# Attention scores of a two-layer trunk: 64-row four-pass matmuls replaced by stacked 128-row and 64-row rounded matmuls

## Chip, cores and metric

The kernel runs on one core of one Trainium2 chip. The metric is device time in microseconds (us) for one execution of the whole program: the median of three runs is 4472.39 us (4468.75 to 4473.05). One more execution was taken with the hardware profiler, and every row below comes from it.

## What is computed

A trunk of two layers over 2048 tokens of width 1024. Layer 0 mixes tokens with an mLSTM, layer 1 with dilated attention; each is followed by a mixture of experts. The change touches the attention alone. One K and one V set is projected from the residual stream after layer 0, the query in layer 1, and both q and k are rotated by position. There are three groups of eight heads of 64 columns, with (window, dilation) = (128, 1), (512, 4) and (2048, 16). In each group a query sees 128 keys back at its dilation, and itself:

```python
qb, kw = to_blocks(q), with_prev(to_blocks(k))      # blocks of 128 of every dilation-th token, and the block ahead
sc = jnp.einsum('brnqhe,brnkhe->brnhqk', qb, kw) * (dh ** -0.5)
sc = jnp.where(valid, sc, -jnp.inf)                  # band of 128 keys
pr = jnp.exp(sc - max(sc)); o = pr @ vw / sum(pr)
```

## The kernel before

The program is a row of phases with a barrier between them; each phase writes out, engine by engine, the order of its instructions, and semaphores tie the engines together. Three kinds of phase matter here.

**Phases pk and pq** (`project`, lines 1951 to 2269) project and rotate k and q in 16 tiles of 128 tokens. Per tile TensorE multiplies three banks of 512 columns, each by 24 rounded matmuls (F32R, a float32 read at reduced precision; the weights and the rows are already split into a high and a low part, and three of the four products are summed). VectorE multiplies by sine and cosine (`rotate`, lines 2230 to 2242), GpSimd adds (`rope_sums`), TensorE turns the result (`roped_transposes`, into the PSUM tiles `rt`), ScalarE copies it to the single buffer `rT` (`turned`, line 2161) after it has waited for the store of the tile before, and SyncE stores it to `kT` or `qT` (`store_roped`, line 2047). `skewed` (lines 86 to 103) runs the stages of an engine in the order of its list, each a fixed number of tiles ahead or behind. Phase pk also finishes layer 0: VectorE normalises the rows (lines 1821 to 1838), and SyncE's list for a tile begins with a load that waits for the normalised rows and ends with `store_roped`.

**Phase at** (`attention`, lines 2272 to 2498) takes 12 head pairs, four of each dilation in turn, in 8 groups of two blocks: 96 groups, 32 of each dilation. A pair's q, k and v are loaded whole into one of two buffers, with the two heads of a pair in rows 0 to 63 and 64 to 127 of q and k. A group has four score matmuls (`scores`, line 2398), one for each block and head, in float32, over 64 rows, with 256 keys where there is a block ahead and 128 where there is none. At dilation 1 the first group of a pair, at dilation 4 every second group has one block of each; at dilation 16 no block has one ahead. q and k are read at a step of the dilation, 4 or 64 bytes apart or 16. Then VectorE masks (line 2480), ScalarE takes the exponential, TensorE turns the weights (`turn`, line 2412) and multiplies by v (`weigh`, line 2425). TensorE's order is scores of group n+2, turn of n+1, weigh of n.

**Line numbers** of the rows are those of the kernel before. In row names the phase stands ahead (`at_bs` is the score tile, `at_bt` the turned weights, `at_bo` the output, `pk_rT` the turned k). PE is TensorE, PEld its weight loads, DVE VectorE, ACT ScalarE, POOL GpSimd, SP SyncE. A float32 matmul of this kernel is two load and matmul records in the trace, a rounded one a single record of each.

Of the kernel before, what the change touches and what calls it, by code (L numbers as in the profile page):

```python
# [1950 lines left out]
def project(nc, d, which, fw):  # L1951
# [12 lines left out]
    with Phase(nc, f"p{which}") as ph:  # L1964
# [30 lines left out]
        out_dram = {"vo": "vo", "k": "kT", "v": "v", "q": "qT"}[which]  # L1995
# [16 lines left out]
        with nc.Block() as block:  # L2012
            @block.sync
            def _(sp):
# [64 lines left out]
                for j in range(1 if roped_out else 2):  # L2079
                    sp.wait_ge(st[j], 16 * NT if roped_out else 16 * NT // 2)  # L2080

            @block.tensor
            def _(pe):
# [38 lines left out]
            def _(act):  # L2122
# [67 lines left out]
            def _(dve):  # L2190
# [52 lines left out]

                combining = cb.vector_stages(dve) if fused else []
                stages = combining[:1] + [(split, 1), (rest_of_weights, 1)] if fused else [(split, 1), (rest_of_weights, 1)]
                if roped_out:
                    stages += [(lambda c, j: rotate(c, j, 0), 0)] + combining[1:2] + [(lambda c, j: rotate(c, j, 1), 0), (lambda c, j: rotate(c, j, 2), 0)]
# [24 lines left out]
def attention(nc, d, mw):  # L2272
# [51 lines left out]
    def loads(hpi):  # L2324

        return sum(2 + PIECES[h // HP] for h in range(hpi % 2, hpi + 1, 2))
# [5 lines left out]
    with Phase(nc, "at") as ph:  # L2332
        ident = ph.sb("ident", [P, P])
        band = ph.sb("band", [P, 2 * P])
        q = ph.sb("q", [P, 2, S])
        k = ph.sb("k", [P, 2, S])
# [9 lines left out]
        in_sem, stored = ([ph.sem(f"{n}{j}") for j in range(2)] for n in ("in", "stored"))  # L2346

        with nc.Block() as block:
            @block.sync
            def _(sp):  # L2350
                sp.dma_start(ident[:, :], d["consts"][:, C_ID:C_ID + P]).then_inc(c_in, 16)
                sp.dma_start(band[:, :], d["consts"][:, C_BAND:C_BAND + 2 * P]).then_inc(c_in, 16)

                def load(hpi):
# [3 lines left out]
                    sp.dma_start(q[:, par, :], d["qT"][g * HP + hp]).then_inc(in_sem[par], 16)  # L2358
                    sp.dma_start(k[:, par, :], d["kT"][g * HP + hp]).then_inc(in_sem[par], 16)
# [26 lines left out]
            def _(pe):  # L2386
                pe.wait_ge(c_in, 32)

                def scores(x):
                    if x.jj == 0:  # L2390
# [3 lines left out]
                    for jb, hh in ((0, 0), (0, 1), (1, 0), (1, 1)):  # L2394
                        t0, dil = x.t0[jb], x.dil
                        rows = slice(hh * DH, (hh + 1) * DH)
# [6 lines left out]
                def turn(x):  # L2403
# [4 lines left out]
                    for jb, hh in x.units:  # L2408
                        pe.wait_ge(p_ready, 4 * x.n + 2 * hh + jb + 1)
                        for half in range(2 if x.prev[jb] else 1):  # L2410
                            s = x.slots[jb, hh, half]
                            ins = nc.tensor.transpose(bt[s // 4][:, s % 4, :], pr[:, x.n % 2, 2 * hh + jb, half * P:(half + 1) * P], ident[:, :])
# [88 lines left out]
def trunk(nc, d):  # L2501
# [35 lines left out]
    "kT": ((G * HP, P, S), F32), "qT": ((G * HP, P, S), F32), "cs": ((P, NT * DH), F32), "v": ((S, G * BH * VW), F32), "o": ((G, S, HP * OW), F32),  # L2537
# [26 lines left out]
```

## Time and profile before

| | |
|---|---|
| median of three runs | 4472.39 us |
| the profiled execution | 4467.35 us |
| its span, first to last instruction | 4465.5 us |
| mean granted TensorE clock | 0.922 of full speed |
| phase pk, first to last of its products (line 2105) | 2055.4 to 2374.4 us |
| phase pq, likewise | 2713.9 to 2997.9 us |
| phase at, first DMA to last product with v | 3012.0 to 3368.1 us |

The profiled execution lies 5 us under the median, and what is worked out from its rows is added to its own time first. The span holds every phase in turn, so that a phase that takes longer moves all behind it. A row of an engine's order of time (timeline) merges neighbours of one line: its start, the time from the first start to the last end, the number of instructions in it. Loads and matmuls of TensorE are pipelined, so that these times overlap by the pipeline's depth.

### The profile page before, as it was taken

Reading aid. Unit: us, or ns where it says so; the run is one execution under the profiler, and the core shown is the slowest. Engines: PE = TensorE matmul, PEld = TensorE weight load, DVE = VectorE, ACT = ScalarE, POOL = GpSimd, SP = SyncE. Lnnn points to the kernel's source line nnn. Section 1 sums busy time; section 2 is a strip of 40 time slices with the busy share of each in tenths; the row PEclk is TensorE's granted clock in tenths of the full one; section 3 lists DMA queues with packets and bytes.
Section 4 is the critical chain, followed back from the end, with each engine's and each line's share of the span. In section 5 each row is a group of like instructions: output and inputs, shape, how many; then the busy total and the mean of one; then the engine's idle time right before and its main releaser. Section 6 shows DMA issues by size and latency. Waiting matters only on the chain. (4 is left out here: it accounts for less than half of the span.)

```text
span 4465.5 us, 53701 instructions
## 1 busy us (share of the span) xinstructions
PE 3870.9 (87%) x17436; PEld 2851.2 (64%) x17436; DVE 2155.0 (48%) x4720; ACT 1407.4 (32%) x2975; POOL 537.9 (12%) x469
## 2 busy tenths in 40 slices
PE   6899795979949999994996998989996949999990
PEld 2788674868835655653885776877885735655550
DVE  6000213865545555555763333224435845555557
ACT  1222202632213333331222113226565513333334
POOL 0111000110001111103540002321000001111103
PEclk9999896989959999997998999999998959999995
DMA  8322311643229999995555443225454429999988
GB/s 316 113 94 85 132 57 56 219 148 115 75 94 388 387 390 391 388 338 196 184 162 178 166 148 111 71 61 176 135 154 166 135 96 391 387 391 388 389 333 315
DMA packets 637044, 951.05 MB, mean 213 GB/s; under 512 B 41741, under 2 KB 499357, under 8 KB 615645
## 3 DMA queue, kind: packets, MB, share of 16 engines
q1 hardware_dynamic: 581902, 772.84, 50.1%
q0 software_dynamic: 27360, 99.63, 5.8%
q10 hardware_dynamic: 27648, 76.89, 4.4%
q8 instruction: 72, 1.18, 0.1%
q14 instruction: 62, 0.51, 0.0%
HBM read 746.62 MB, written 202.65 MB: 213 GB/s over the span
## 5 line engine op out<-in xcount | busy, mean ns | idle before, releaser
L1516 PE MATMUL ex_gu<-ex_wgu,ex_hT 128*128 128x512 f32 x2016 | 911.1, 595 | 10.3 <-DMA ex_wgu<-in_moe_w_up_dram 6.7
L1516 PEld LDWEIGHTS ex_gu<-ex_wgu,ex_hT 128*128 128x128 f32 x2016 | 375.2, 191 | 387.0 <-issue 377.0
L1643 DVE TENSOR_TENSOR ex_wds<-ex_wd,ex_wds 128x2048 fp32r<-128x2048 f32 x126 | 288.8, 2292 | 247.5 <-ACT ex_wds L1576 247.5
L1534 PE MATMUL ex_acc<-ex_wds,ex_aT 128*128 128x512 f32 x1512 | 384.8, 403 | 7.7 <-DVE ex_aT L1639 7.7
L2105 PE MATMUL pvo_mm<-pvo_ws,pvo_hT 128*128 128x512 f32 x1536 | 358.2, 394 | 17.5 <-POOL pvo_hT L2254 17.5
L2105 PEld LDWEIGHTS pvo_mm<-pvo_ws,pvo_hT 128*128 128x128 f32 x1536 | 290.6, 190 | 78.9 <-POOL pvo_hT L2254 18.3
L1534 PEld LDWEIGHTS ex_acc<-ex_wds,ex_aT 128*128 128x128 f32 x1512 | 277.6, 190 | 65.2 <-DVE ex_aT L1639 8.1
L991 PE MATMUL am_acc<-am_ws,am_yT 128*128 128x512 f32 x1152 | 295.3, 412 | 19.0 <-issue 19.0
L1591 ACT ACTIVATE ex_sg<-ex_gu 128x256 f32<-128x256 f32 x126 | 48.3, 383 | 833.2 <-PE ex_gu L1516 833.2
L2105 PE MATMUL pk_mm<-pk_ws,pk_hT 128*128 128x512 f32 x1152 | 275.6, 398 | 27.6 <-DVE pk_part L2242 16.8
L2105 PE MATMUL pv_mm<-pv_ws,pv_hT 128*128 128x512 f32 x1152 | 269.9, 395 | 18.0 <-DVE pv_hT L2227 18.0
L2105 PE MATMUL pq_mm<-pq_ws,pq_hT 128*128 128x512 f32 x1152 | 268.4, 394 | 19.5 <-POOL pq_hT L2254 19.5
L2105 PEld LDWEIGHTS pv_mm<-pv_ws,pv_hT 128*128 128x128 f32 x1152 | 217.9, 190 | 74.0 <-issue 18.4
L991 PEld LDWEIGHTS am_acc<-am_ws,am_yT 128*128 128x128 f32 x1152 | 220.4, 196 | 69.8 <-issue 20.4
L2105 PEld LDWEIGHTS pk_mm<-pk_ws,pk_hT 128*128 128x128 f32 x1152 | 217.5, 191 | 73.6 <-issue 17.2
L1484 POOL COPY ex_tokb<-ex_tok 128x1 int32 (+1 forms) x126 | 22.9, 182 | 1994.7 <-PE ex_tp L1505 1034.7
L2105 PEld LDWEIGHTS pq_mm<-pq_ws,pq_hT 128*128 128x128 f32 x1152 | 217.2, 190 | 65.1 <-issue 20.2
L1569 ACT ACTIVATE ex_hT<-ex_tp,ex_cols 128x128 f32<-128x128 f32 x504 | 189.4, 457 | 168.0 <-issue 116.4
L1576 ACT ACTIVATE ex_wds<-ex_wd 128x2048 fp32r<-128x2048 f32 x126 | 242.1, 1922 | 0.0
L2480 DVE CUSTOM_DVE_ANT_0 at_pr<-at_bs,at_band 128x256 f32<-128x256 f32 (+1 forms) x384 | 117.9, 362 | 212.8 <-PE at_bs L2398 212.6
L1651 DVE TENSOR_TENSOR ex_a<-ex_sg,ex_gu 128x256 f32<-128x256 f32 x126 | 53.2, 422 | 335.9 <-ACT ex_sg L1591 335.9
L392 PE MATMUL pqk_mm<-pqk_hT,pqk_ws 128*128 128x512 f32 x768 | 180.0, 396 | 24.8 <-DVE pqk_hT L457 24.8
(329 smaller groups left out, 5593.9 us busy)
## 6 DMA issues: line engine op xcount, KB each, us to landing
ex_wgu<-in_moe_w_gate_dram SPq DMA_DIRECT2D x126, 1024.0 KB, 9.0
ex_wgu<-in_moe_w_up_dram SPq DMA_DIRECT2D x126, 1024.0 KB, 12.3
ex_wd<-in_moe_w_down_dram SPq DMA_DIRECT2D x126, 1024.0 KB
ybuf_scratch<-ex_y ACTq DMA_DIRECT2D x126, 512.0 KB
mod_w<-in_ada_w_dram SPq DMA_DIRECT2D x12, 2048.0 KB
pv_m_w<-in_ada_w_dram SPq DMA_DIRECT2D x16, 1536.0 KB, 7.6
vo_scratch<-pvo_vo SPq DMA_DIRECT2D x16, 1024.0 KB, 3.9
x_scratch<-am_x SPq DMA_DIRECT2D x32, 512.0 KB, 3.1
```

Of the source, the lines that this page charges most:

```text
L392: ins = nc.tensor.matmul(out_bank, ws[:, b, k, cols], hT[:, j, a, k, :], start=(k == 0 and n == 0), stop=(k == KD - 1 and n == 2))
L991: ins = nc.tensor.matmul(acc[j][half][:, :], yT[:, j, a, k, :], ws[:, b, k, half * CH:(half + 1) * CH], start=(k == 0 and n == 0), stop=(k ...
L1484: nc.gpsimd.tensor_copy(tokb[:, j:j + 1], tok[:, ds(b, 1)])
L1516: ins = nc.tensor.matmul(gu[j][:, :, :], hT[:, j, k, :], wgu[:, jw, k, :, :], start=(k == 0), stop=(k == KD - 1))
L1534: ins = nc.tensor.matmul(acc[half][:, :], aT[:, hi_a, k, :], wds[:, j, hi_w, k, half * CH:(half + 1) * CH], start=(k == 0 and n == 0), sto ...
L1569: ins = nc.scalar.activation(hT[:, j, k, :], tp[0][:, k, :], ACT.Identity, bias=cols[:, 0, k:k + 1], scale=cols[:, 1, k:k + 1])
L1576: nc.scalar.activation(wds[:, j, 0, :, :], wd[:, j, :, :], ACT.Copy).then_inc(whi_ready, 1)
L1591: nc.scalar.activation(sg[:, :], gu[j][:, 0, :], ACT.Silu).then_inc(sg_ready, 1)
L1643: nc.vector.tensor_tensor(wds[:, j, 1, :, :], wd[:, j, :, :], wds[:, j, 0, :, :], ALU.subtract).then_inc(wlo_ready, 1)
L1651: nc.vector.tensor_tensor(a[:, :], sg[:, :], gu[j][:, 1, :], ALU.mult).then_inc(a_ready, 1)
L2105: ins = nc.tensor.matmul(mm[g][:, :], hT[:, j, a, k, :], ws[:, b, k, g * CH:(g + 1) * CH], start=(k == 0 and n == 0), stop=(k == KD - 1 an ...
L2480: nc.vector.tensor_tensor_reduce(out=pr[:, x.n % 2, 2 * hh + jb, 0:n], in0=bs[x.n % 2][hh][:, jb, 0:n], in1=band[:, 2 * P - n:2 * P], scal ...
```

## The change

- `rT` doubles to two parts, rounded. ScalarE writes the high part (rounded) as it did; VectorE, in a new stage `turned_lo` between `rotate` of banks 1 and 2, subtracts it from the turned PSUM tile and writes the low part, three instructions of 128x512 for a tile. `store_roped` waits for these and stores both parts, to `khi` and `klo` or `qhi` and `qlo`. The next `roped_transposes` waits for the low part too.
- In attention q holds both parts of one head over the 128 rows (high and low), once for each head of the pair; `kh` holds the high part of k twice over the rows; `kl` holds the low parts of both heads. A score block is two rounded matmuls into one PSUM range: stacked q against doubled `kh` over 128 rows, then the high part of q against `kl` over the head's 64 rows. Low times low is left out.
- A pair's loads of q and k grow from two DMAs and 2 MB to nine and 5 MB, eight of them into 64 rows each. The first pair's first four blocks, and their part of v, are loaded ahead of all else, the constants and the rest behind them.

```diff
@@ project
-            rT = ph.sb("rT", [P, G, 4, P])
+            rT = ph.sb("rT", [P, 2, G, 4, P], F32R)
                 def store_roped(c, j):
-                    sp.wait_ge(rT_ready, G * c + G)
+                    sp.wait_ge(rl_ready, G * c + G)
                     settle(sp, waited)
-                    sp.dma_start(d[out_dram][:, :, ds(c * P, P)].rearrange("g p t -> p g t"),
-                                 rT[:, :, :, :].rearrange("p g h t -> p (g h) t")).then_inc(st[0], 16)
+                    for part in range(2):
+                        sp.dma_start(d[out_dram[part]][:, :, ds(c * P, P)].rearrange("g p t -> p g t"),
+                                     rT[:, part, :, :, :].rearrange("p g h t -> p (g h) t").bitcast(F32)).then_inc(st[0], 16)
...
                     pe.wait_ge(roped_ready, c + 1)
-                    wait_from(pe, rT_ready, G * c)
+                    wait_from(pe, rl_ready, G * c)
...
-                    wait_from(act, st[0], 16 * c)
+                    wait_from(act, st[0], 32 * c)
                     for g in range(G):
                         act.wait_ge(rt_ready, G * c + g + 1)
-                        nc.scalar.activation(rT[:, g, :, :], rt[g][:, :, :], ACT.Copy).then_inc(rT_ready, 1)
+                        nc.scalar.activation(rT[:, 0, g, :, :], rt[g][:, :, :], ACT.Copy).then_inc(rT_ready, 1)
...
+                def turned_lo(c, j):
+                    for g in range(G):
+                        dve.wait_ge(rT_ready, G * c + g + 1)
+                        v.tensor_tensor(rT[:, 1, g, :, :], rt[g][:, :, :], rT[:, 0, g, :, :], ALU.subtract).then_inc(rl_ready, 1)
...
-                    stages += [...] + combining[1:2] + [(lambda c, j: rotate(c, j, 1), 0), (lambda c, j: rotate(c, j, 2), 0)]
+                    stages += [...] + combining[1:2] + [(lambda c, j: rotate(c, j, 1), 0), (turned_lo, -1), (lambda c, j: rotate(c, j, 2), 0)]
@@ attention
-        q = ph.sb("q", [P, 2, S])
-        k = ph.sb("k", [P, 2, S])
+        q = ph.sb("q", [P, 2, 2, S])
+        kh = ph.sb("kh", [P, 2, 2, S])
+        kl = ph.sb("kl", [P, 2, S])
...
+                def load_rows(i, par, tok, sem):
+                    for hh in range(2):
+                        for low in range(2):
+                            sp.dma_start(q[half[hh ^ low], par, hh, tok], d[("qhi", "qlo")[low]][i][half[hh], tok]).then_inc(sem, 16)
+                            sp.dma_start(kh[half[low], par, hh, tok], d["khi"][i][half[hh], tok]).then_inc(sem, 16)
+                    sp.dma_start(kl[:, par, tok], d["klo"][i][:, tok]).then_inc(sem, 16)
+                load_rows(0, 0, slice(0, HEAD * P), first_in)
...
-                    if x.jj == 0:
+                    if x.n == 0:
+                        pe.wait_ge(first_in, 16 * 10)
+                    elif x.jj == (0 if x.hpi else HEAD // 2):
                         pe.wait_ge(in_sem[x.par], 16 * loads(x.hpi))
...
-                        ins = nc.tensor.matmul(bs[x.n % 2][hh][:, jb, 0:n], q[rows, x.par, t0:t0 + (P - 1) * dil + 1:dil],
-                                               k[rows, x.par, first:first + (n - 1) * dil + 1:dil], start=True, stop=True)
+                        nc.tensor.matmul(out, q[:, x.par, hh, mine].bitcast(F32R), kh[:, x.par, hh, keys].bitcast(F32R), start=True, stop=False)
+                        ins = nc.tensor.matmul(out, q[half[hh], x.par, hh, mine].bitcast(F32R), kl[half[hh], x.par, keys].bitcast(F32R), start=False, stop=True)
```

TensorE in phase at, the scores of a group whose first block has none ahead, with what stands around them, before (`bs00` and `bs01` are the PSUM tiles of the two heads):

```order
L2425 MATMUL at_bo1<-at_v,at_pT 128x65 x8
L2398 MATMUL at_bs00<-at_k,at_q 128x128
L2398 MATMUL at_bs01<-at_k,at_q 128x128
L2398 MATMUL at_bs00<-at_k,at_q 128x256
L2398 MATMUL at_bs01<-at_k,at_q 128x256
L2412 MATMUL at_bt0<-at_ident,at_pr 128x128 x4
```

The same place now:

```order
L2452 MATMUL at_bo1<-at_v,at_pT 128x65 x8
L2425 MATMUL at_bs00<-at_kh,at_q 128x128
L2426 MATMUL at_bs00<-at_kl,at_q 128x128
L2425 MATMUL at_bs01<-at_kh,at_q 128x128
L2426 MATMUL at_bs01<-at_kl,at_q 128x128
L2425 MATMUL at_bs00<-at_kh,at_q 128x256
L2426 MATMUL at_bs00<-at_kl,at_q 128x256
L2425 MATMUL at_bs01<-at_kh,at_q 128x256
L2426 MATMUL at_bs01<-at_kl,at_q 128x256
L2439 MATMUL at_bt0<-at_ident,at_pr 128x128 x4
```

Four matmuls of 64 rows, the two heads in turn, became eight, in which one of 128 rows (`kh`) and one of 64 (`kl`) alternate.

VectorE in phase pk, from the last of `rotate` on bank 1 to the normalising behind bank 2, before:

```order
L2242 TENSOR_TENSOR pk_part<-pk_mm1,pk_csb 128x256
L2239 TENSOR_TENSOR pk_part<-pk_mm2,pk_csb 128x256
L2240 TENSOR_TENSOR pk_part<-pk_mm2,pk_csb 128x256
L2241 TENSOR_TENSOR pk_part<-pk_mm2,pk_csb 128x256
L2242 TENSOR_TENSOR pk_part<-pk_mm2,pk_csb 128x256
```

And now:

```order
L2244 TENSOR_TENSOR pk_part<-pk_mm1,pk_csb 128x256
L2249 TENSOR_TENSOR pk_rT<-pk_rt0,pk_rT 128x512
L2249 TENSOR_TENSOR pk_rT<-pk_rt1,pk_rT 128x512
L2249 TENSOR_TENSOR pk_rT<-pk_rt2,pk_rT 128x512
L2241 TENSOR_TENSOR pk_part<-pk_mm2,pk_csb 128x256
L2242 TENSOR_TENSOR pk_part<-pk_mm2,pk_csb 128x256
L2243 TENSOR_TENSOR pk_part<-pk_mm2,pk_csb 128x256
L2244 TENSOR_TENSOR pk_part<-pk_mm2,pk_csb 128x256
```

The three subtractions, which wait for ScalarE's copies and so for the store ahead, stand in front of the last bank's rotation and of the normalising.

## Rows read from the trace of the kernel before

**Rows 1.** The page: span, and TensorE's busy time, share and instructions.

```profile
span 4465.5 us, 53701 instructions
PE 3870.9 (87%) x17436; PEld 2851.2 (64%) x17436; DVE 2155.0 (48%) x4720; ACT 1407.4 (32%) x2975; POOL 537.9 (12%) x469
```

**Rows 2.** Windows: length, busy PE, PEld, DVE, ACT, POOL; clock, DMA share, GB/s.

```profile
3012.00:3024.70 12.70, 0.00 (x0) 0.01 (x1) 0.00 (x0) 1.28 (x1) 0.00 (x0) 0.50 0.95 318
3062.00:3145.00 83.00, 83.00 (x695) 73.04 (x694) 45.03 (x203) 56.24 (x135) 0.00 (x0) 1.00 0.51 153
3151.00:3265.00 114.00, 114.00 (x763) 90.64 (x764) 46.90 (x234) 62.13 (x158) 0.00 (x0) 1.00 0.47 141
3290.00:3362.00 72.00, 72.00 (x560) 64.29 (x558) 26.13 (x225) 56.64 (x169) 0.00 (x0) 1.00 0.64 190
```

**Rows 3.** Waits in attention: who for whom, us in total, times, longest.

```profile
DVE at_pr L2480 <- PE at_bs L2398: 212.6, 96, 26.8
```

**Rows 4.** TensorE in time at dilation 1: start, length, instructions; window ends at 3108.2.

```profile
3104.28 1.13 PE L2398 MATMUL at_bs<-at_k,at_q 64*128 64x256 f32 x8
3105.35 1.09 PE L2412 MATMUL at_bt<-at_ident,at_pr 128*128 128x128 f32 x8
...
3108.10 0.49 PE L2398 MATMUL at_bs<-at_k,at_q 64*128 64x256 f32 x2
```

**Rows 5.** Line 2398 at dilations 1, 4, 16: ns min/median/max of loads, matmuls.

```profile
L2398 PEld LDWEIGHTS at_bs<-at_k,at_q x176: 182/187/330, 3063.1 to 3142.3; 64*128 64x128 f32 x176
L2398 PE MATMUL at_bs<-at_k,at_q x176: 272/376/637, 3063.1 to 3142.7; 64*128 64x256 f32 x164, 64*128 64x128 f32 x12
...
L2398 PE MATMUL at_bs<-at_k,at_q x216: 412/627/822, 3150.7 to 3264.3; 64*128 64x256 f32 x80, 64*128 64x128 f32 x28
...
L2398 PEld LDWEIGHTS at_bs<-at_k,at_q x152: 288/307/308, 3313.3 to 3360.5; 64*128 64x128 f32 x152
L2398 PE MATMUL at_bs<-at_k,at_q x152: 389/390/576, 3313.3 to 3360.7; 64*128 64x128 f32 x152
```

**Rows 6.** Weight loads of rounded 128-row matmuls in time, phase pk.

```profile
2146.64 10.75 PEld L2105 LDWEIGHTS pk_mm<-pk_ws,pk_hT 128*128 128x128 f32 x48
```

**Rows 7.** Weight loads in time where row counts change elsewhere (1*128: one row).

```profile
3477.49 0.29 PEld L1001 LDWEIGHTS am_bl<-am_br,am_ones 1*128 1x128 f32 x2
3477.83 0.86 PEld L1003 LDWEIGHTS am_bl<-am_wr,am_hT 128*128 128x128 f32 x7
...
814.86 0.96 PEld L686 LDWEIGHTS ml_bR<-ml_rowbm,ml_sel 4*128 4x128 f32 x8 [0.33 <-issue]
815.94 0.42 PEld L688 LDWEIGHTS ml_bK<-ml_ident,ml_kT 128*128 128x128 f32 x4
```

**Rows 8.** TensorE in time at dilation 4 (full, mixed group) and 16.

```profile
3197.98 2.20 PE L2398 MATMUL at_bs<-at_k,at_q 64*128 64x256 f32 x8
3202.65 1.75 PE L2398 MATMUL at_bs<-at_k,at_q 64*128 64x128 f32 x8
3313.31 1.23 PE L2398 MATMUL at_bs<-at_k,at_q 64*128 64x128 f32 x8
```

**Rows 9.** Phase pk in time, one tile: SyncE's issues, VectorE, ScalarE.

```profile
2139.36 0.35 SPq L1774 DMA_DIRECT2D pk_x<-x_scratch  x1
...
2141.27 1.29 DVE L2227 TENSOR_TENSOR pk_hT<-pk_tp,pk_hT 128x512 fp32r<-128x512 f32 x2 [2.00 <-ACT pk_hT L2146]
...
2149.53 1.58 ACT L2161 ACTIVATE pk_rT<-pk_rt 128x512 f32<-128x512 f32 x3 [0.93 <-DMA kT_scratch<-pk_rT]
2152.42 0.42 DVE L2239 TENSOR_TENSOR pk_part<-pk_mm,pk_csb 128x256 f32<-128x256 f32 x1 [2.69 <-PE pk_mm L2105]
...
2157.96 0.35 SPq L1774 DMA_DIRECT2D pk_x<-x_scratch  x1
```

**Rows 10.** The stores of phase pq, by tile: issue to landing.

```profile
DMA to landing us min/median/max: 4.1/4.1/4.6
```

**Rows 11.** TensorE in time at the start of attention, third group's scores.

```profile
3029.48 0.80 PE L2398 MATMUL at_bs<-at_k,at_q 64*128 64x256 f32 x2
```

More of the change, by code:

```diff
@@ L1983, in project @@
             roped = ph.sb("roped", [P, G, BH, 2, HH])
-            rT = ph.sb("rT", [P, G, 4, P])
+            rT = ph.sb("rT", [P, 2, G, 4, P], F32R)
+            rl_ready = ph.sem("rl_ready")
             rt = [ph.ps(f"rt{i}", [P, 4, P]) for i in range(G)]
@@ L1994, in project @@
         w_dram = w_dram if which in ("k", "v") else w_dram[0]
-        out_dram = {"vo": "vo", "k": "kT", "v": "v", "q": "qT"}[which]
+        out_dram = {"vo": "vo", "k": ("khi", "klo"), "v": "v", "q": ("qhi", "qlo")}[which]
         full_st, ones_ready = ph.sem("full_st"), ph.sem("ones_ready")
@@ L2079, in _ @@
                 for j in range(1 if roped_out else 2):
-                    sp.wait_ge(st[j], 16 * NT if roped_out else 16 * NT // 2)
+                    sp.wait_ge(st[j], 32 * NT if roped_out else 16 * NT // 2)
             @block.tensor
@@ L2246, in _ @@
                 if roped_out:
[L2247 removed]
+                    stages += [(lambda c, j: rotate(c, j, 0), 0)] + combining[1:2] + [(lambda c, j: rotate(c, j, 1), 0), (turned_lo, -1), (lambda c, j: rotate(c, j, 2), 0)]
                 skewed(dve, stages + (lm.vector_stages(dve) if lm else []))
@@ L2324, in loads @@
     def loads(hpi):
-        return sum(2 + PIECES[h // HP] for h in range(hpi % 2, hpi + 1, 2))
+        return sum(9 + PIECES[h // HP] for h in range(hpi % 2, hpi + 1, 2))
     def stores(hpi):
@@ L2346, in attention @@
         in_sem, stored = ([ph.sem(f"{n}{j}") for j in range(2)] for n in ("in", "stored"))
+        first_in = ph.sem("first_in")
+        HEAD = 4
+        half = [slice(0, DH), slice(DH, P)]
         with nc.Block() as block:
@@ L2350, in _ @@
             def _(sp):
+                def load_rows(i, par, tok, sem):
[5 more added lines that the diff above has]
+                load_rows(0, 0, slice(0, HEAD * P), first_in)
+                v_rows = d["v"][:, 0:OW].rearrange("(j i) c -> i j c", i=P)
+                sp.dma_start(v[:, 0, 0:HEAD, :], v_rows[:, 0:HEAD, :]).then_inc(first_in, 16)
                 sp.dma_start(ident[:, :], d["consts"][:, C_ID:C_ID + P]).then_inc(c_in, 16)
@@ L2357, in load @@
                         sp.wait_ge(pv_ready, PER * (hpi - 1))
-                    sp.dma_start(q[:, par, :], d["qT"][g * HP + hp]).then_inc(in_sem[par], 16)
-                    sp.dma_start(k[:, par, :], d["kT"][g * HP + hp]).then_inc(in_sem[par], 16)
+                    load_rows(hpi, par, slice(0 if hpi else HEAD * P, S), in_sem[par])
+                    if hpi == 0:
+                        sp.dma_start(v[:, 0, HEAD:, :], v_rows[:, HEAD:, :]).then_inc(in_sem[0], 16)
+                        return
                     col = (g * HP + hp) * OW
@@ L2395, in scores @@
                         t0, dil = x.t0[jb], x.dil
-                        rows = slice(hh * DH, (hh + 1) * DH)
                         first, n = (t0 - P * dil, 2 * P) if x.prev[jb] else (t0, P)
-                        ins = nc.tensor.matmul(bs[x.n % 2][hh][:, jb, 0:n], q[rows, x.par, t0:t0 + (P - 1) * dil + 1:dil],
-                                               k[rows, x.par, first:first + (n - 1) * dil + 1:dil], start=True, stop=True)
+                        mine, keys = slice(t0, t0 + (P - 1) * dil + 1, dil), slice(first, first + (n - 1) * dil + 1, dil)
+                        out = bs[x.n % 2][hh][:, jb, 0:n]
+                        nc.tensor.matmul(out, q[:, x.par, hh, mine].bitcast(F32R), kh[:, x.par, hh, keys].bitcast(F32R), start=True, stop=False)
+                        ins = nc.tensor.matmul(out, q[half[hh], x.par, hh, mine].bitcast(F32R), kl[half[hh], x.par, keys].bitcast(F32R), start=False, stop=True)
                         if jb:
@@ L2409, in turn @@
                         pe.wait_ge(p_ready, 4 * x.n + 2 * hh + jb + 1)
-                        for half in range(2 if x.prev[jb] else 1):
-                            s = x.slots[jb, hh, half]
-                            ins = nc.tensor.transpose(bt[s // 4][:, s % 4, :], pr[:, x.n % 2, 2 * hh + jb, half * P:(half + 1) * P], ident[:, :])
+                        for side in range(2 if x.prev[jb] else 1):
+                            s = x.slots[jb, hh, side]
+                            ins = nc.tensor.transpose(bt[s // 4][:, s % 4, :], pr[:, x.n % 2, 2 * hh + jb, side * P:(side + 1) * P], ident[:, :])
                     ins.then_inc(t_ready, 1)
@@ L2536 @@
     "ybuf": ((NB * P, D), F32),
-    "kT": ((G * HP, P, S), F32), "qT": ((G * HP, P, S), F32), "cs": ((P, NT * DH), F32), "v": ((S, G * BH * VW), F32), "o": ((G, S, HP * OW), F32),
+    "khi": ((G * HP, P, S), F32), "klo": ((G * HP, P, S), F32), "qhi": ((G * HP, P, S), F32), "qlo": ((G * HP, P, S), F32), "cs": ((P, NT * DH), F32), "v": ((S, G * BH * VW), F32), "o": ((G, S, HP * OW), F32),
 }
```

## The prediction

> **What bounds the kernel now.** I read the page first: TensorE is busy for 87% of the span [rows 1]. The windows of attention then show that there it is never idle: 83.00 of 83.00 us at dilation 1, 114.00 of 114.00 at 4, 72.00 of 72.00 at 16, at a granted clock of 1.00 (2.4 GHz), while VectorE has at most 54% and ScalarE 79% [rows 2]. The waits agree: the only large one is VectorE's for scores, 212.6 us over 96 groups [rows 3]. So in attention a time on TensorE is a time of the kernel, and I cost the score block by what TensorE does with it.
>
> In order of time the block of a full group at dilation 1 takes 1.07 us until the turns begin (3104.28 to 3105.35), in a period of 3.82 us (3104.28 to 3108.10) [rows 4]. The last of these rows, cut off at 3108.2, holds two matmuls in 0.49 us, begun within 0.1 us of each other: the two heads, in different rows of the array, run **side by side**. That also follows from the sum: eight records, each a median 0.376 us long with its pipeline [rows 5], stand in 1.07 us. One after the other, 256 float32 columns in two passes would take twice 0.225 x 256 / 512 = 0.225 us for each of eight records, 1.8 us (0.225 us for 512 rounded columns: 48 loads in 10.75 us, the last 0.19 long [rows 6]). So half of the four passes that the change saves is already saved.
>
> **The change, part by part: the scores.** Three prices are needed.
>
> - *Load.* Loads that follow each other without hindrance come every 0.11 us: seven in 0.86, the last 0.19 long [rows 7]. At a step of 16 bytes or more a load is a median 0.307 instead of 0.187 us [rows 5], 0.12 longer, so I take 0.22.
> - *Stream.* 256 rounded columns take half of 0.225, 0.11 us; 128 take 0.055. With steps between the keys, today's float32 record of 256 columns grows from 0.376 to 0.627 us [rows 5]; 0.25 more on about 0.22 is a factor of two, and 128 columns at dilation 16 with 0.390 are as long as 256 without steps. For a rounded pass with steps no row exists. Bounds: 0.11 (no penalty) and 0.47 (as long as now, though half the passes) for 256 columns. I take 0.22, the same factor of two.
> - *Change of row count.* Here the two instructions of one row are followed by those of 128, in one accumulation and with no wait in the code between. The second load of one row starts at 3477.49 + 0.29 - 0.18 = 3477.60, the next load at 3477.83: 0.23 apart instead of 0.11 [rows 7]. From four rows to 128 it is 814.86 + 0.96 - 0.19 = 815.63 to 815.94, 0.31 apart [rows 7]. Both fit one reading: the load of another row count starts only when the matmul ahead has streamed, and 0.09 us later (0.11 load + 0.03 for 36 columns + 0.09; 0.11 + 0.11 + 0.09). So at a change nothing overlaps: each matmul costs 0.09 + load + stream.
>
> Today a score block has such a change at either end, and they stay. Inside it there is none, and now there are seven, since 128 and 64 rows alternate. The first matmul, 128 rows behind 128, has its load hidden (with steps, all but 0.16 us). The blocks, against today's [rows 4, 8] (lengths less the 0.07 by which they reach over the turns):
>
> - dilation 1: 0.11 + 7 x (0.09 + 0.11 + 0.11) = 2.28 against 1.06: +1.22, x 32 = 39 us
> - dilation 4, full: 0.38 + 7 x (0.09 + 0.22 + 0.22) = 4.09 against 2.13: +1.96, x 16 = 31
> - dilation 4, mixed: 0.27 + 3 x 0.42 + 4 x 0.53 = 3.65 against 1.68: +1.97, x 16 = 32
> - dilation 16: 0.27 + 7 x (0.09 + 0.22 + 0.11) = 3.21 against 1.16: +2.05, x 32 = 66
>
> Sum **+168 us**, all of it on the path, since TensorE has no idle time there; ScalarE and VectorE only wait longer. With no penalty for steps the same sum gives 39 + 17 + 21 + 52 = 129, with the long one 39 + 62 + 55 + 96 = 252. That the second matmul's 64 rows could again lie beside another head's doesn't help, as a 128-row one stands between.
>
> **Phase pk.** VectorE gets three subtractions a tile, about 0.65 us each (two of the same shape in 1.29 us [rows 9]), 1.95 us, into a pause of 2.69 us ahead of bank 2's rotation [rows 9]. The work would be hidden; the wait is not. ScalarE's copy waits today until 2149.53 for the store of the tile before, issued behind the load at 2139.36 [rows 9]: 10.2 us after the tile's normalising ended. Nobody waits for that copy today but the next store. Now the subtractions wait for it, behind them on VectorE stand rotation 2 and the normalising, and the normalised rows release SyncE's next load and so the next store: a **loop**. Its store has 768 KB more: 4.1 us if it took as long as a store of phase pq with its latency [rows 10], 2.5 at 318 GB/s [rows 2], 0 if both ran beside each other; I take 3.3. The loop is 10.2 + 3.3 + 0.6 (first copy) + 1.95 + 5.5 (rotation 2 and normalising, 2152.42 to 2157.96) = 21.6 us, against 18.6 for a tile today (2139.36 to 2157.96), which TensorE sets. About ten tiles have both the normalising and the store: +3.0 x 10 = **+30 us**. Bounds: 18.3 us, under today's, so 0; and with the gathers of GpSimd in the same stretch 4.2 a tile, 42.
>
> **Ends and the start.** The last tile of pk and of pq adds a subtraction and the longer store, 0.6 + 2.5: +6 us. In pq nothing else follows: its VectorE has no normalising behind the subtraction. Attention starts earlier but its third group (two blocks are ahead in the first four) now needs the whole pair: 6.3 MB at 318 GB/s [rows 2] is 20 us and about 2 to land, 3034, where that group started at 3029.48 [rows 11]: +5 us; 0 if the first two groups hide it, +17 if the 64-row loads ran at half the rate. Later pairs (6.3 MB and a 1.1 MB store in 40 us or more) are hidden; at half the rate they just would be.
>
> The sum: 168 + 30 + 6 + 5 = +209 us on the profiled execution's 4467.35, 4676; the median stands 5 us above that execution, so **4681 us**.
>
> **The Trainium skill.** The page "TensorE: Matmul & The Clock Gate" ("Step-by-step: what each phase is for") has weight loads pulled ahead of running matmuls, where row groups don't conflict or the load goes to the background weight buffer. The rows agree between matmuls of one row count; between one row and 128 they don't [rows 7]. If the page held there too, the first rival below would stand. The page "SBUF — State Buffer" ("Specifications (TRN2)") has 16-byte lines that want two hits for full rate. That both steps cost about the same [rows 5] agrees; if the line alone set the pace, whatever the passes, the second rival would stand.
>
> **Rivals.**
>
> - *Changes of row count are free for rounded matmuls* (or the 64-row ones are issued as whole-height ones, and the change isn't one). Then loads set the pace: 8 x 0.11 = 0.88 at dilation 1, 8 x 0.22 = 1.76 with steps: 32 x -0.18, 16 x -0.37, 16 x +0.08, 32 x +0.60 = +9 us, 4522 in all. If the loads of rounded q with steps also took 0.11, the streams set the pace, -6 - 6 - 6 - 9 = -27 us, and with the loop of pk hidden and the start free, 4451 us, **faster**. It decides where a change costs under 0.03 us with its load hidden (the 27 us less the 6 of the ends, over 96 x 7 changes). For it: no row has rounded operands at a change. Against: it shows at every row count here, in both directions, and rounded and float32 matmuls of 128 rows follow each other alike.
> - *The steps cost a rounded pass what they cost the four* (0.47 us for 256 columns): 252 instead of 168, 4765 us. For it: the pace may be that of reading. Against: a contiguous rounded column already comes at twice the pace of a float32 record's.
> - *No penalty of steps, loop of pk hidden:* 129 + 6 = 4607.
> - *The array's clock falls*, as rows with an idle TensorE show it (0.50 ahead of attention [rows 2]): beyond 4770. Against: between two changes the pauses are a tenth of a microsecond.
>
> **How the numbers follow.** Changes paid: 0.87, of it 0.60 with the factor of two, 0.16 without a penalty, 0.11 with the long one. Changes free: 0.09. The clock or something else: 0.04. The range of 4600 to 4770 holds the first case with pk hidden or not, and both bounds of the step. Left out are the free changes, the clock, and combinations of the worst. Faster by over 0.2% needs the free change with quick loads: 0.04; within 0.2% (9 us, about what a measurement of this kernel can tell from no change): 0.03; slower: 0.93.
>
> **What would show it.** Right: score blocks of 2.3, 4.1 and 3.2 us, with 0.3 to 0.5 us from load to load, TensorE still never idle, and a longer pause of VectorE on ScalarE's copies in pk, with 21 to 22 us from load to load on SyncE. Wrong: loads of 64 rows that start while the 128-row matmul ahead still streams, score blocks under 1.8 us, or 18.6 us a tile in pk.

## The result, and the profile after

The changed kernel takes 4888.67 us (median of 4 runs, 4866.67 to 4901.98) against 4470.57 us for the kernel before, measured beside it: 1.0933 times as long, interval 1.0910 to 1.0955. That is 418 us more, where 209 were forecast, and lies beyond the range. The page of the changed kernel (span; TensorE's busy time, share and instructions; its granted clock in 40 slices):

```profile
span 4883.9 us, 53941 instructions
...
PE 4255.3 (87%) x17436; PEld 3151.0 (65%) x17436; DVE 2230.0 (46%) x4816; ACT 1437.8 (29%) x2975; POOL 613.5 (13%) x469
...
PEclk9999987899599999899899999556555787999995
```

As many matmuls as before, the same busy share of 87% [rows 1], and 384 us more busy time. The digits 5 and 6 in slices 26 to 31 are attention, which ran at 1.00 before [rows 2]. The windows of attention after: dilation 1 up to 3290, a piece of it up to 3325, dilation 4, dilation 16 (length; busy PE, PEld, DVE, ACT, POOL; clock, DMA share, GB/s):

```profile
3094.00:3290.00 196.00, 196.00 (x693) 157.93 (x692) 47.89 (x199) 61.09 (x132) 12.06 (x5) 0.50 0.42 105
3303.00:3325.00 22.00, 22.00 (x136) 17.26 (x135) 8.63 (x36) 10.69 (x25) 0.00 (x0) 1.00 1.06 254
3339.00:3605.00 266.00, 266.00 (x929) 216.90 (x928) 62.83 (x289) 87.19 (x193) 0.00 (x0) 0.51 0.48 112
3605.00:3782.00 177.00, 177.00 (x623) 148.92 (x624) 31.20 (x246) 72.80 (x185) 0.00 (x0) 0.50 0.56 132
```

TensorE is never idle, and yet it was granted the lower of its two levels, 1.2 GHz, for nearly all of it. The one large wait of before, VectorE's for scores [rows 3], grew from 212.6 us to this:

```profile
DVE at_pr L2507 <- PE at_bs L2426: 510.1, 163, 22.8
```

What that does to a block shows in TensorE in time (start, length, instructions). First a group of dilation 1 at 0.50, then one at 1.00:

```profile
3099.17 0.56 PE L2425 MATMUL at_bs<-at_kh,at_q 128*128 128x256 f32 x1
3099.66 0.58 PE L2426 MATMUL at_bs<-at_kl,at_q 64*128 64x256 f32 x1
3100.17 0.58 PE L2425 MATMUL at_bs<-at_kh,at_q 128*128 128x256 f32 x1
...
3103.23 1.97 PE L2439 MATMUL at_bt<-at_ident,at_pr 128*128 128x128 f32 x8
3104.99 3.51 PE L2452 MATMUL at_bo<-at_v,at_pT 128*128 128x65 f32 x16
3108.26 0.56 PE L2425 MATMUL at_bs<-at_kh,at_q 128*128 128x256 f32 x1
```

```profile
3308.07 0.36 PE L2425 MATMUL at_bs<-at_kh,at_q 128*128 128x256 f32 x1
3308.36 0.38 PE L2426 MATMUL at_bs<-at_kl,at_q 64*128 64x256 f32 x1
3308.67 0.39 PE L2425 MATMUL at_bs<-at_kh,at_q 128*128 128x256 f32 x1
...
3310.56 1.09 PE L2439 MATMUL at_bt<-at_ident,at_pr 128*128 128x128 f32 x8
3311.48 1.90 PE L2452 MATMUL at_bo<-at_v,at_pT 128*128 128x65 f32 x16
3313.19 0.36 PE L2425 MATMUL at_bs<-at_kh,at_q 128*128 128x256 f32 x1
```

At 1.00 the score block takes 2.49 us (3308.07 to 3310.56) and the group 5.12; at 0.50 it is 4.06 and 9.09. Before, the group took 3.82 [rows 4]. The turns and products, which the change doesn't touch, take nearly twice as long at 0.50: 1.76 and 3.27 us, against 0.92 and 1.71 in the same kernel at 1.00 and 0.93 and 1.82 before ([rows 4], with the products between its last two rows):

```profile
3106.28 1.90 PE L2425 MATMUL at_bo<-at_v,at_pT 128*128 128x65 f32 x16
```

Where the 418.4 us of span lie, by first and last matmuls of each phase:

| stretch | before | after | more |
|---|---|---|---|
| up to the first matmul of pk (nothing changed there) | 2055.4 | 2061.9 | 6.5 |
| pk | 319.0 | 343.2 | 24.2 |
| pk's last to pv's first matmul | 26.4 | 30.1 | 3.7 |
| pv and pq | 597.1 | 596.4 | -0.7 |
| pq's last to attention's first matmul | 26.8 | 29.7 | 2.9 |
| attention up to the third group's turns | 9.8 | 32.8 | 23.0 |
| attention from there to its last product | 333.6 | 691.6 | 358.0 |
| what follows | 1097.4 | 1098.2 | 0.8 |

The first row is no effect: that stretch ended between 2051.4 and 2061.0 in the runs below, whatever they changed.

### The profile page after: what moved, and what is told of

Read it like the earlier page. It is cut to its first block and busy times, and to the rows that moved or that the text cites. A ratio compares the mean times of both kernels' runs of the same rounds, so it can differ in the third digit from the quotient of the medians.

```text
span 4883.9 us, 53941 instructions
## 1 busy us (share of the span) xinstructions
PE 4255.3 (87%) x17436; PEld 3151.0 (65%) x17436; DVE 2230.0 (46%) x4816; ACT 1437.8 (29%) x2975; POOL 613.5 (13%) x469
## 5 line engine op out<-in xcount | busy, mean ns | idle before, releaser
L2452 PEld LDWEIGHTS at_bo<-at_v,at_pT 128*128 128x128 f32 x1200 | 256.9, 321 | 0.0
L2452 PE MATMUL at_bo<-at_v,at_pT 128*128 128x65 f32 x1200 | 255.0, 397 | 0.0
L2473 ACT ACTIVATE at_pr<-at_pr,at_o 128x256 f32<-128x256 f32 (+1 forms) x384 | 157.6, 455 | 282.6 <-DVE at_o L2507 279.8
```

The source lines that it names most:

```text
L2452: ins = nc.tensor.matmul(bo[x.n % 2][:, jb, hh, 0:DH + 1], pT[:, x.n % 2, x.slots[jb, hh, half], :], v[:, x.par, j, hh * VW:hh * VW + DH + ...
L2473: nc.scalar.activation(part, part, ACT.Exp, scale=-1.0, bias=o[:, x.par, x.blocks[jb], hh, DH + 1:DH + 2]).then_inc(p_ready, 1)
```

## The experiments

**Phase pk and the ends alone.** The projections of the changed kernel with the old attention:

```
-  d["qT"][g * HP + hp] ... d["kT"][g * HP + hp]
+  d["qhi"][g * HP + hp] ... d["khi"][g * HP + hp]
```

> Projections of the changed kernel (both parts written, VectorE's subtractions, doubled stores) with the attention of the kernel before, float32 scores over 64 rows; the low parts are written and not read, so the scores leave them out. It measures phase pk and the ends alone. Theory (the loop store, copy, subtractions, rotation 2, normalising, store): phase pk 343 us instead of 319, 20 to 22 us from load to load on SyncE, in all 4495 to 4510 us, attention as before with the clock at 1.00. Rival (the subtractions hide in the pause and pk is no longer by itself): 4470 to 4478.

Measured: 4495.13 us against 4472.44, ratio 1.0060 [1.0042, 1.0077], 23 us more. pk took 335.7 us, attention 343.2 as before at a clock of 1.00. The wait is where it was foreseen. Phase pk of the changed kernel in time: SyncE's issues over one tile, VectorE's subtractions, ScalarE's copies (in brackets the idle time before, and who ended it):

```profile
2197.86 0.37 SPq L1774 DMA_DIRECT2D pk_x<-x_scratch  x1
...
2201.25 3.53 SPq L2049 DMA_DIRECT2D klo_scratch<-pk_rT  x1
2217.85 0.37 SPq L1774 DMA_DIRECT2D pk_x<-x_scratch  x1
```

```profile
2210.34 1.89 DVE L2249 TENSOR_TENSOR pk_rT<-pk_rt,pk_rT 128x512 fp32r<-128x512 f32 x3 [2.28 <-ACT pk_rT L2163]
```

```profile
2209.71 1.58 ACT L2163 ACTIVATE pk_rT<-pk_rt 128x512 fp32r<-128x512 f32 x3 [2.78 <-DMA klo_scratch<-pk_rT]
```

The copy waits for the low part's store, the subtractions for the copy; from load to load 20.0 us here and 21.9 in the tile before, against 18.6 [rows 9].

**The row count kept at 128.** The low part of k per head, with zeros in the other head's rows:

```
-  matmul(out, q[half[hh], x.par, hh, mine], kl[half[hh], x.par, keys], start=False, stop=True)
+  matmul(out, q[:, x.par, hh, mine], kl[:, x.par, hh, keys], start=False, stop=True)
```

> The second matmul of each score takes all 128 rows: the low part of the keys is loaded per head into its 64 rows, the other 64 rows are zero, and the row count never changes in a score block. The streams and the columns are those of the changed kernel. Theory (the pauses at the changes of row count hold the granted clock at 0.50 in attention): without them the clock stands at 1.00 through attention, score blocks of dilation 1 take about 0.9 us, those with steps 1.8 to 2.5, attention about 345 to 375 us, and the whole kernel about 4500 to 4550 us with the costs of pk and of the start left in. Rival (rounded score matmuls over 128 rows hold the clock down by themselves, the changes only add their pauses): the clock stays near 0.5 in attention, turns and products at 0.213 us each as in the changed kernel, attention about 600 us, the whole about 4770. Second rival (the late start of attention, at 0.50, is what the clock does not recover from): also near 0.5.

Measured: 4652.42 us, ratio 1.0401 [1.0383, 1.0418]; neither number. By dilation:

```profile
3086.00:3238.00 152.00, 118.92 (x945) 118.37 (x944) 60.60 (x271) 75.81 (x180) 12.11 (x5) 0.85 0.85 192
3238.00:3403.00 165.00, 143.21 (x932) 141.62 (x931) 58.68 (x291) 79.09 (x192) 0.00 (x0) 0.90 0.83 181
3403.00:3551.00 148.00, 130.89 (x619) 130.28 (x619) 28.67 (x246) 65.78 (x185) 0.00 (x0) 0.50 0.72 158
```

Three things part here. Without changes of row count the clock is 0.85 and 0.90 instead of mostly 0.50 at dilation 1 and 4, and blocks take 1.0 and 2.1 us. TensorE is now idle for 33 us at dilation 1: what the slower scores had hidden, the load of the next pair, comes out (88.1 us of waits for it in attention). And at dilation 16 the clock is 0.50 though no row count changes inside a block. The falls themselves go with those waits: at dilation 1 and 4 the clock fell only with or just behind one (2.5 to 11.0 us each) and was back within 9 us of its end, and the fall into dilation 16 came with one of 5.7 us and stayed. TensorE without a wait at dilation 4, then at dilation 16:

```profile
3276.00:3307.00 31.00, 31.00 (x212) 30.74 (x211) 14.38 (x70) 19.17 (x47) 0.00 (x0) 1.00 0.80 170
3395.10:3432.30 37.20, 37.20 (x176) 37.09 (x176) 8.06 (x65) 16.78 (x47) 0.00 (x0) 0.50 0.72 155
```

The changed kernel stood at 0.50 for the 220 us from 3082 to 3302 with no wait at all. So the changes of row count hold the clock down, and they aren't the only thing that does. The second rival, the late start, is answered too: this run began with a wait of 16.1 us at 0.50, and its clock rose.

**Fewer changes.** The two heads' 128-row matmuls, then both 64-row ones (high and low stand for the two matmul lines):

```
-  for jb, hh in ((0, 0), (0, 1), (1, 0), (1, 1)):  high(hh); low(hh)
+  for jb in range(2):
+      for hh in range(2):  high(hh)
+      for hh in range(2):  low(hh)
```

> Same matmuls as in the changed kernel in another order: per block of 128 rows the two heads' 128-row matmuls, then the two 64-row ones, which may then lie side by side; three changes of row count inside a score block instead of seven. By the price of a change found at full clock in the changed kernel (0.31 us for a matmul of 256 columns with its load unhidden, against 0.11 without), a block at dilation 1 takes 4 x 0.11 + 2 x 0.11 + 3 x 0.2 = 1.26 us instead of 2.49. Theory: fewer pauses, so the clock stays at 1.00 for more of attention, wholly if three are few enough: then about 4560 to 4600 us. If three are still enough to hold it at 0.50: turns and products stay at 0.213 us and the whole comes to about 4780. Rival (the count of changes has nothing to do with the clock): 0.50 through most of attention, about 4780.

Measured: 4708.17 us (4704.36 and 4711.98), ratio 1.0530. At 1.00 the block at dilation 1 takes 1.5 us (1.26 expected). The clock:

```profile
3084.00:3244.00 160.00, 149.57 (x945) 130.63 (x944) 60.74 (x270) 76.08 (x180) 12.12 (x5) 0.79 0.73 179
3244.00:3462.00 218.00, 218.00 (x928) 193.71 (x928) 58.93 (x288) 80.00 (x192) 0.00 (x0) 0.50 0.58 137
```

Between the two others at dilation 1, 0.50 at dilation 4. Here too both falls came with a wait for a pair (5.1 us from 3140.5 on, 5.3 from 3228.6 on). The clock was back 41 us after the first and not in the 228 us of unbroken work after the second: three changes a block are enough to keep it down there, not shown to bring it down.

**More work for the array, with the changes left in.** First each 128-row matmul three times:

```
+  for again in range(3):
       matmul(out, q[:, x.par, hh, mine], kh[:, x.par, hh, keys], start=True, stop=again < 2)
```

> The changed kernel with work added: each 128-row matmul of the scores is issued three times into the same place, each time from the start, so eight more matmuls in a block of eight, with the seven changes of row count left as they are. The added ones stream with their load hidden. Theory (what holds the clock down is the small share of time in which TensorE streams, not the changes as such): the clock stands above 0.6 over attention, and though there is more work the kernel takes no longer than the changed one, about 4770 to 4890 us. Rival (the changes as such, or 0.50 once begun): the clock stays at 0.50 and the added work costs 8 x 0.213 us a block at dilation 1 and about 8 x 0.3 with steps, some 200 us more, 5090.

Measured: 4955.19 us (4939.32 and 4971.06), between theory and rival. Then the changed kernel with both score matmuls in float32:

```
-  q[...].bitcast(F32R), kh[...].bitcast(F32R)
+  q[...], kh[...]
```

> The changed kernel with its scores in float32 on the same stacked operands: same order, same seven changes of row count in a block, same steps and loads; each score matmul gives the array more work (0.215 us a record of 256 float32 columns at full clock against 0.11 rounded). Theory (the share of time in which the array works): the clock stands at 1.00 for more of attention than in the changed kernel (there 0.55 in the mean), and if it does so throughout, attention takes about 600 us instead of 724, though TensorE does twice the work on scores: the whole 4770 to 4890 us. Rival (the changes of row count as such hold it at 0.50): 0.50 throughout, and the doubled passes come on top at half clock, 8 x 0.21 us a block at dilation 1: the whole above 4950 us.

Measured: 5189.56 us, ratio 1.1607. Their clocks at dilation 1 and 4 (two rows of the first kernel, two of the second; dilation 16 was 0.50 in both):

```profile
3090.00:3314.00 224.00, 224.00 (x1183) 186.58 (x1181) 64.68 (x270) 78.96 (x180) 12.07 (x5) 0.77 0.49 120
3314.00:3640.00 326.00, 326.00 (x1186) 276.91 (x1185) 62.86 (x288) 87.38 (x193) 0.00 (x0) 0.51 0.39 91
```

```profile
3096.00:3403.00 307.00, 307.00 (x1184) 199.22 (x1183) 65.58 (x271) 81.57 (x180) 12.05 (x5) 0.71 0.33 81
3403.00:3815.00 412.00, 412.00 (x1184) 275.90 (x1182) 62.56 (x288) 87.33 (x192) 0.00 (x0) 0.52 0.31 72
```

My theory in its simple form, more work in the same blocks and the clock rises, doesn't hold. At dilation 1 the clock was up for longer than in the changed kernel, at 4 and 16 not at all, and the work cost more than the clock gave back.

**The changes without steps.** The changed kernel reading columns side by side, so that dilation 4 and 16 compute other scores:

```
-  mine, keys = slice(t0, t0 + (P - 1) * dil + 1, dil), slice(first, first + (n - 1) * dil + 1, dil)
+  own = x.blocks[jb] * P
+  mine, keys = slice(own, own + P), slice(own + P - n, own + P)
```

> The changed kernel reading q and k without steps in all dilations (the scores of dilation 4 and 16 are other ones); the seven changes of row count in a block stay. Theory (changes of row count hold the clock down by themselves, as at dilation 1 in the changed kernel): 0.50 for most of attention, at dilation 4 and 16 too, and because a contiguous matmul at half clock takes 0.51 us at 256 columns, as long as one with steps, attention takes 690 to 740 us and the whole 4850 to 4900. Rival (the steps hold the clock down, and dilation 1 merely started low): near 1.00 at dilation 4 and 16, blocks of 2.5 and 2.0 us, attention about 560 us, the whole about 4720.

Measured: 4872.05 us (4844.46 and 4899.64), with clocks of 0.61, 0.53 and 0.50. The steps weren't what held the clock down at dilation 4, and at 0.50 a contiguous block (4.1 us) is hardly shorter than one with steps (4.2). Much as expected; attention, at 688 us, came out just under its range.

**Three passes of 64 rows.** High by high, high by low, low by high, each head in its own half of the rows, and a pair loaded by four transfers of 128 rows:

```
+  for m, (low, keep) in enumerate(((0, kh), (0, kl), (1, kh))):
+      for hh in range(2):
+          matmul(out[hh], q[half[hh], x.par, low, mine], keep[half[hh], x.par, keys], start=m == 0, stop=m == 2)
```

> High and low part are not stacked: each head keeps its 64 rows, three rounded passes (high by high, high of q by low of k, low of q by high of k), the two heads issued in turns, so that they can lie side by side; no change of row count inside a block, and a pair is loaded by four transfers of 128 rows (1 MB each) instead of nine, eight of them of 64 rows. Projections as in the changed kernel. Theory (the granted clock follows how much of the time the array works; changes of row count, rounded passes slowed by steps and waits for transfers all thin it): blocks of dilation 1 about 0.7 us at a clock of 1.00; with steps a rounded pass is set by reading, 0.2 to 0.3 us a pass, and the clock falls to 0.50 at dilation 16 as in the run with 128 rows throughout; no waits for the pairs. Attention 380 to 450 us, the whole 4520 to 4600 us. Rival (only the changes of row count hold the clock down): 1.00 throughout attention, 300 to 330 us, the whole 4450 to 4480 us.

Measured: 4538.40 us, ratio 1.0144 [1.0122, 1.0165]. Blocks take 0.9 us at dilation 1 (0.7 expected) and 1.7 at dilation 4, a little less than float32's, with the clock up. At dilation 16, 128 columns a matmul, it falls, and attention takes 385 us, as the theory had it:

```profile
3066.00:3176.00 110.00, 110.00 (x1071) 103.60 (x1068) 60.35 (x271) 75.84 (x180) 12.13 (x5) 1.00 0.67 220
3176.00:3309.00 133.00, 133.00 (x1055) 123.92 (x1053) 57.49 (x288) 76.16 (x192) 0.00 (x0) 0.99 0.59 192
3309.00:3431.00 122.00, 122.00 (x745) 115.18 (x744) 28.90 (x248) 65.67 (x185) 0.00 (x0) 0.56 0.51 166
```

It also shows the transfers. GB/s over the same stretch, 3130 to 3320, in 40 slices, of the changed kernel and of this one:

```profile
GB/s 0 0 0 0 0 198 216 217 212 287 301 135 3 0 0 0 0 0 2 0 210 217 217 221 304 295 99 3 0 0 0 0 0 0 3 222 217 210 214 321
```

```profile
GB/s 334 225 1 0 359 429 333 228 2 3 210 424 372 288 47 0 5 226 431 367 287 30 5 0 78 424 406 307 128 3 0 95 421 400 304 123 5 0 178 419
```

While the 64-row pieces of a pair arrive, 217 GB/s; with 128 rows 420. The Trainium skill says so on its page "SBUF — State Buffer" ("Door 1: The DMA port swizzle"): the rate depends on how many ports the partitions reach, and one half of the rows reaches half of them. The rows agree.

**The stores of pk first.** The same kernel with SyncE's order changed in pk:

```
-  skewed(sp, stages + [(store_rows, 1)] + [(store_roped, -1)])
+  skewed(sp, [(store_roped, -1)] + stages + [(store_rows, 1)])
```

> The kernel of the run before this one, and in phase pk SyncE issues the two stores of turned keys at the head of its step instead of at its end, ahead of the load that waits for the normalised rows. The loop store, copy, subtractions, rotation 2, normalising, store then loses rotation 2 and the normalising (5.5 us): 16 us, under the 18.6 us that TensorE needs for a tile. Theory (that loop is what lengthens pk): pk back to 319 to 323 us, the whole 17 to 24 us less than without it. Rival (the longer pk comes from the added 768 KB a tile among the gathers and other transfers, wherever the store is issued): no difference.

Measured: 4519.02 us against 4538.40, 19 less; pk 320.0 us instead of 342.3. The loop was it; the added bytes, which stayed, cost 1 us at most (pk took 319.0 before).

**Rounding alone.** The kernel with the old attention again, its scores one rounded pass:

```
-  q[rows, ...], k[rows, ...]
+  q[rows, ...].bitcast(F32R), k[rows, ...].bitcast(F32R)
```

> Projections of the changed kernel with the attention of the kernel before, as in the run that measured the projections alone (low parts written and not read, left out of the scores), but the scores are one rounded pass instead of float32. Same reads, same steps, same loads, 64 rows side by side, no change of row count: only the array's work on a score falls. Theory (the clock follows how much of the time the array works): 1.00 at dilation 1; at dilation 4 and 16, where the steps set the pace of reading and the pass does less work in nearly the same time, it falls to 0.50 in part or wholly, and attention then takes longer than the 338 us of the float32 scores though it computes less. Rival (rounding or fewer passes do nothing to the clock): 1.00 throughout, attention 290 to 325 us, the whole 4450 to 4485.

Measured: 4459.35 us, ratio 0.9976 [0.9966, 0.9986]. Dilation 16 with float32 scores (the first run above), then with rounded ones:

```profile
3305.00:3380.00 75.00, 74.95 (x583) 67.09 (x583) 27.04 (x232) 58.36 (x173) 0.00 (x0) 1.00 0.63 186
```

```profile
3264.00:3360.00 96.00, 92.70 (x504) 85.88 (x503) 28.82 (x248) 65.30 (x186) 0.00 (x0) 0.60 0.49 145
```

The score block there halved, from 1.2 to 0.6 us, and the 32 groups went from 80.9 to 95.7 us, since turns and products nearly doubled. Same operands, same steps, same transfers, no change of row count inside a block; what is less is TensorE's work on a score, half as many weight loads and matmuls in the trace. The fall came with a pause of TensorE: it now outran ScalarE, and when that was late once, it waited.

```profile
3281.54 0.68 PE L2405 MATMUL at_bs<-at_k,at_q 64*128 64x128 f32 x4
3284.82 1.12 PE L2419 MATMUL at_bt<-at_ident,at_pr 128*128 128x128 f32 x4 [2.60 <-ACT at_pT L2459]
```

Then the clock stayed at 0.50 to the end, with TensorE busy for 70.00 of 70.00 us from 3290 on. With the three passes it had fallen with no pause at all, at about 3324, TensorE busy for 24.00 of the 24.00 us before that. In all, attention is shorter (307.7 us against 343.2), since dilation 1 and 4 kept 1.00; there the expectation of a longer attention failed.

**Steps or short matmuls.** The three passes without steps, with the edit shown above:

> The kernel with three passes of 64 rows, reading q and k without steps in all dilations: each block reads its columns side by side, so that the scores of dilation 4 and 16 are other ones; the number of columns, loads, waits and transfers is kept. Theory (at dilation 16 the steps thin the rounded passes and the clock falls): it now stays at 1.00 to the end of attention, score blocks at dilation 4 take 0.9 us instead of 1.7 and at dilation 16 0.7 to 0.9 instead of 1.5; dilation 16 takes 65 to 80 us instead of 121, attention 285 to 310 us unless transfers become the bound. Rival (it is the short matmuls of 128 columns, with a load each, that thin them at dilation 16): 0.50 there again, groups of about 3.7 us, 110 us for dilation 16.

Measured: 4509.07 us. At dilation 4, 106.1 us at 1.00. At dilation 16 the clock fell all the same:

```profile
3281.00:3399.00 118.00, 114.13 (x737) 107.32 (x736) 28.67 (x248) 65.22 (x185) 0.00 (x0) 0.58 0.53 172
```

It stood at 1.00 for some 19 us (blocks of 0.8 us), fell with a pause of TensorE of about 4 us, and didn't come back in 100 us of nearly unbroken work. So steps aren't needed to hold it down there, and the rival is right in that; whether it would have fallen without the pause, this run doesn't tell.

**What the runs add up to.** Rounded passes at dilation 1 and 4, float32 at 16, stores first, the first pair in three pieces:

```
+  passes = ((0, kh), (0, kl), (1, kh)) if x.g < 2 else ((0, kh),)
```

> A version made from what the runs showed: three rounded passes of 64 rows for dilation 1 and 4, and for dilation 16 the float32 scores of the kernel before (its third of q and k is written once, unrounded, its low parts are neither made nor loaded); the stores ahead of the load in pk; the first pair of attention loaded in three pieces. Theory: the clock stays at 1.00 throughout attention; dilation 1 takes 109 us, dilation 4 133, dilation 16 81, together 323 against 331.5 before; pk 319 to 321 us; the start no later than before. In all 4460 to 4475 us, within 0.3% of the kernel before. Rival (the clock falls at the end of dilation 4 or is not set by the rounded passes with steps): 0.50 at dilation 16 again, 4510 us.

Measured: 4465.51 us (11 runs), ratio 0.9988 [0.9979, 0.9997]: the clock at 1.00, 0.99 and 1.00, the dilations 109.5, 133.0 and 80.9 us, pk 318.9. About as fast as before; what rounding gains is 8 us of attention, as expected.

## Why the prediction was wrong

- **What bounds.** Right: TensorE was the path in attention and stayed so.
- **The price of a change.** Right. In the group at 1.00 a matmul of 256 columns comes every 0.31 us, as forecast (0.09 + 0.11 + 0.11), 2.49 us a block against 2.28: the first of the eight intervals is 0.29 where 0.11 was counted. The products ahead of it took 1.71 us instead of 1.82.
- **The steps.** Right in the sum, in part by luck. Dilation 4 at 1.00, then at 0.50:

```profile
3334.90 0.57 PE L2425 MATMUL at_bs<-at_kh,at_q 128*128 128x256 f32 x1
3335.40 0.59 PE L2426 MATMUL at_bs<-at_kl,at_q 64*128 64x256 f32 x1
3335.93 0.60 PE L2425 MATMUL at_bs<-at_kh,at_q 128*128 128x256 f32 x1
...
```

```profile
3351.66 0.56 PE L2425 MATMUL at_bs<-at_kh,at_q 128*128 128x256 f32 x1
3352.15 0.60 PE L2426 MATMUL at_bs<-at_kl,at_q 64*128 64x256 f32 x1
3352.68 0.60 PE L2425 MATMUL at_bs<-at_kh,at_q 128*128 128x256 f32 x1
```

  0.50 to 0.53 us apart in both; 0.53 was forecast, for 1.00. The blocks took 4.2, 3.7 to 3.8 and 3.3 us, against 4.09, 3.65 and 3.21. But nearly all of them ran at 0.50, where a contiguous matmul of 256 columns took 0.51 us: in the run of the changes without steps the block of dilation 16 took 3.21 us. That a sum for 1.00 fits at 0.50 is luck, and its parts, 0.22 for the load and 0.22 for the stream, no run shows apart.
- **The sum of the scores.** From the third group's turns to the start of the last products, the score blocks (92 of the 96) took 336.7 us instead of 127.1, the turns 125.0 instead of 69.2, the products 226.8 instead of 135.6. With the blocks of dilation 1 at 2.49 us the scores would have added 40 + 67 + 68 = 175 us; for these blocks 163 of the 168 were forecast. The rest, 35 at dilation 1, 56 on turns and 91 on products, 182 us together, is the clock.
- **The step that failed** is the rival "the array's clock falls", given 0.04 with everything else unnamed, against it only that "between two changes the pauses are a tenth of a microsecond". The sum prices the score blocks alone, at 1.00, and puts turns and products at nothing; they took 147 us more. I took a low clock to be the sign of an idle engine. The trace of before already held a stretch that says otherwise, which the prediction doesn't use: the routing phase behind attention, TensorE in time and a window inside it.

```profile
3624.85 20.69 PE L1300 MATMUL rt_slot<-rt_ohb,rt_ohr 128*128 128x128 f32 x64 [12.18 <-DVE rt_ohr L1394]
```

```profile
3630.00:3640.00 10.00, 10.00 (x33) 7.89 (x32) 10.00 (x48) 0.00 (x0) 0.00 (x0) 0.50 0.01 2
```

  TensorE busy for 20.69 us without a gap, 0.32 us a matmul, at 0.50 throughout. It began at 0.50, behind 12.18 us of idle time, so that the row shows a clock that doesn't rise under a busy engine, not one that falls. With it the case would have deserved a chance of its own and a price: turns and products, 205 us before, at up to twice their time. The Trainium skill warns of the share itself, on "Perfetto Trace Analysis" ("Identifying the Most-Contended Engine"): matmul busy time is a poor measure of how close a kernel is to what TensorE can do. The runs agree: busy for all of 196.00 us at 0.50.
- **Phase pk.** Right mechanism: +24 us in the profiled execution, 17 to 23 in the other runs with these projections and SyncE's old order, +30 forecast (0 to 42). The loop took 21.1 us in the mean of nine tiles; 21.6 and about ten tiles were forecast. The ends: +7 (pk to pv, pq to attention), +6 forecast.
- **The start.** +23 us instead of +5, at the bound of +17 and beyond. The third group's scores began 32.5 us after the first issue (3049.3 to 3081.8), against 16.6 before (3012.9 to 3029.5): 16 us more, by which the 64-row loads came about as late as in my upper bound. The other 7 are the scores, turns and products up to the third group's turns, at 0.50. Later pairs stayed hidden only because the scores had become so slow; the run with 128 rows throughout waited 88 us for them.

**What stays open.** Shown is: with changes of row count inside the blocks the clock is mostly at 0.50, without them it is up at dilation 1 and 4; with rounded instead of float32 scores it is lost at dilation 16 and doesn't return, in one run without any pause. Why the blocks of the changed kernel held 1.00 for 34 us (to 3337) and nearly always 0.50 before and after that, and why more work in them lifted it only at dilation 1, no run here told. That the loads, left uncovered at each change, are what thins the work is an inference.

## What to carry to other kernels

Before pricing a change that gives TensorE less to do between the same pauses, or the same in more pauses, look for stretches of the trace where it is busy and its granted clock is low, and price everything on TensorE in that phase at 1.2 GHz as a case with a real chance. Fewer passes were worth nothing here, as row counts alternated: keep a block to one row count, or group what has the same one. Load a tile over all 128 rows, and where a wait is added behind a store, put the store ahead of the loads on its queue.

## What the hardware showed that I had not expected

- The granted clock fell to 0.50 and stayed there for up to 200 us with TensorE busy for 196.00 of 196.00 us. The Trainium skill, on "TensorE: Matmul & The Clock Gate" ("HAM oscillation — how this bites in real kernels"), ties the fall to gaps without matmuls. Gaps do it here too (2.60 us in the run with one rounded pass), but the measurements differ in that no gap was needed, neither to fall (the changed kernel at 3337, three passes of 64 rows at 3324) nor to stay down.
- At dilation 16, halving the score block from 1.2 to 0.6 us ended with a group of 3.28 us instead of 2.59 (medians).
- A rounded matmul of 256 columns with steps, its load uncovered, took 0.53 us at either level of the clock; a contiguous one 0.31 at 1.00 and 0.51 at 0.50.
